# A two-layer hybrid decoder trunk on 8 cores: down sums opened before the last activation block, a third weight block on the oldest tiles, the spatial matmul moved to the end of its unit, and lags counted in matmul time

**Profiler page.** How to read it: one execution, slowest core, us unless ns; L and a number is a source line. 1 busy time by engine, 2 the same in 40 slices (tenths; PEclk the granted TensorE clock), 3 DMA queues, 4 the chain that set the end, 5 groups by cost and what they waited for, 6 DMA issues and landing times.

```text
span 3013.8 us, 46369 instructions; the slowest of 8 cores (3011.2 to 3013.8 us)
## 1 busy us (share of the span) xinstructions
PE 2865.8 (95%) x16251; PEld 1602.2 (53%) x16251; DVE 1408.5 (47%) x2592; ACT 787.5 (26%) x1312; POOL 461.4 (15%) x583
## 2 busy tenths in 40 slices
PE   4899999999989989999999999989998998999998
PEld 3455554544456645555455555454444664555545
DVE  5323235566677732223542323457667764232335
ACT  3210103433444321110331010235335332101022
POOL 2011100232232200110021110013222221101000
PEclk6899999999999999999999999999999999999999
DMA  9133330698677753442073241239875885433222
GB/s 182 26 35 43 36 42 1 64 88 73 73 69 71 70 56 29 48 38 29 1 77 36 25 53 16 36 42 82 79 84 49 80 81 45 45 39 36 20 52 85
DMA packets 445348, 160.95 MB, mean 53 GB/s; under 512 B 423268, under 2 KB 424548, under 8 KB 445092
## 3 DMA queue, kind: packets, MB, share of 16 engines
q0 software_dynamic: 433280, 136.35, 45.7%
q1 hardware_dynamic: 11440, 21.52, 3.3%
q10 hardware_dynamic: 404, 0.13, 0.0%
HBM read 285.54 MB, written 8.86 MB: 98 GB/s over the span
## 4 chain that ended last, share of the span: by engine, by line
PE 87%; DVE 6%; ACT 3%; issue 2%; DMA 1%; POOL 0%; DVEq 0%; ACTq 0%; POOLq 0%; SPq 0%
PE pb L215 86%; DVE n L206 3%; PE pb L218 1%; ACT L195 1%; DVE act L198 1%; DVE sq L198 1%; DMA ring<-ffn_w_down 1%; ACT sq L194 1%; DVE vb L198 1%; ACT L194 0%; ACT rs L195 0%; DMA xst<-x_prompt 0%; DVE vln L203 0%; ACT stmp L194 0%; DVE cv L206 0%
## 5 line engine op out<-in xcount | busy, mean ns | idle before, releaser
L215 PE MATMUL pb<-n,ring 128*128 128x384 bf16 (+2 forms) x10880 | 1935.3, 339 | 28.9 <-DVE n L206 18.4
L215 PEld LDWEIGHTS pb<-n,ring 128*128 128x128 bf16 x10880 | 1063.9, 98 | 866.9 <-issue 48.4
L198 DVE TENSOR_TENSOR act<-pb,stmp 128x512 bf16<-128x512 f32 (+2 forms) x440 | 258.3, 587 | 905.0 <-PE pb L215 817.0
L215 PE MATMUL pb<-act,ring 128*128 128x512 bf16 (+2 forms) x3520 | 631.5, 342 | 44.7 <-DVE act L198 43.2
L194 ACT ACTIVATE stmp<-pb 128x512 f32<-128x512 f32 (+2 forms) x440 | 224.9, 514 | 1328.2 <-PE pb L215 1279.8
L215 PEld LDWEIGHTS pb<-act,ring 128*128 128x128 bf16 x3520 | 347.6, 99 | 324.9 <-issue 55.7
L206 DVE SCALAR_TENSOR_TENSOR h<-pb,h 128x512 f32<-128x512 f32 (+2 forms) x560 | 326.4, 586 | 361.3 <-PE pb L215 360.0
L212 POOL DMA_DIRECT2D ring<-w_in x224 | 185.5, 834 | 631.3 <-PE pb L215 619.8
L212 POOL DMA_DIRECT2D ring<-ffn_w_gate x88 | 78.1, 888 | 1154.5 <-PE pb L215 1135.4
L194 ACT ACTIVATE sq<-h 128x1024 f32<-128x1024 f32 (+2 forms) x120 | 106.1, 889 | 251.9 <-DVE h L206 214.8
L206 DVE SCALAR_TENSOR_TENSOR n<-h,cv,rs 128x512 bf16<-128x512 f32 (+2 forms) x240 | 140.2, 641 | 28.5 <-ACT rs L194 28.5
(11 more groups left out here) (87 smaller groups left out, 1134.2 us busy)
## 6 DMA issues: line engine op xcount, KB each, us to landing
ring<-w_in POOLq DMA_DIRECT2D x224, 256.0 KB, 12.4
ring<-ffn_w_gate POOLq DMA_DIRECT2D x88, 256.0 KB, 5.9
ring<-ffn_w_up POOLq DMA_DIRECT2D x88, 256.0 KB, 7.2
ring<-ffn_w_down POOLq DMA_DIRECT2D x88, 256.0 KB, 10.8
xst<-x_prompt SPq DMA_DIRECT2D x16, 512.0 KB, 7.8
ring<-w_out POOLq DMA_DIRECT2D x32, 256.0 KB, 6.9
y_prompt<-ost SPq DMA_DIRECT2D x16, 512.0 KB, 2.6
bvbc<-b_in SPq DMA_DIRECT2D x4, 512.0 KB, 6.5
```

The source lines that it names most:

```text
L198: return lambda e: e.tensor_tensor(out=out, in0=in0, in1=in1, op=op)
L215: return lambda e: e.matmul(out, lhsT=lhsT, rhs=rhs, start=start, stop=stop)
```

**Timings so far.**

| what | value |
|---|---|
| time, median of 3 runs | 3017.23 us (3016.64 to 3018.21) |
| the profiled execution, its own time | 3014.85 us |
| its span, slowest core (all cores) | 3013.8 us (3011.2 to 3013.8) |
| PE (TensorE matmul) busy | 2865.8 us (95%), 16251 matmuls |
| DVE (VectorE) busy | 1408.5 us (47%) |
| ACT (ScalarE) busy | 787.5 us (26%) |
| mean granted TensorE clock | 0.979 |
| chain that ended last | PE 87%, DVE 6%, ACT 3%, issue 2%, DMA 1% |

**Computes.**

```python
def hybrid_layer(x, conv_buf, ...):
    h = x + 0.5 * swiglu(rms_norm(x, ffn1_norm), ffn1_w_gate, ffn1_w_up, ffn1_w_down)
    n = rms_norm(h, mix_norm)
    u, v, gate_b, gate_c, x_in, g_a, g_b = jnp.split(n @ w_in + b_in, SPLITS, axis=-1)
    u = gelu(u)
    v = layer_norm(gelu(v), v_ln_gain, v_ln_bias)
    y_a = chunk_spatial_gate(u, v, w_spatial, b_spatial)   # u * (tril(W_s) v + b), chunks of 128
    xc = concatenate([conv_buf, gate_c * x_in], axis=1)
    y_b = gate_b * conv3(xc, conv_w)
    m = sigmoid(g_a) * y_a + sigmoid(g_b) * y_b
    h = h + m @ w_out
    h = h + 0.5 * swiglu(rms_norm(h, ffn2_norm), ffn2_w_gate, ffn2_w_up, ffn2_w_down)
    return h, xc[:, -2:], v
# D_MODEL 1024, D_FF 2816, DEPTH 2; rms_norm of the last h gives y
```

**Patch.** In the last group of an FFN the first 4 down sums of a tile (2 while only 4 banks rotate) run their first 5 matmuls before any of them takes the sixth, which reads the last `act` block. In the first group three weight blocks instead of two run on tiles 0 and 1 before tiles 2 to 4. In the mixer's unit the spatial matmul and what reads it come after the six linears. The lags of the side queue are counted in estimated matmul nanoseconds instead of calls of `work`.

```diff
 def work(pe_ns, dve_ns, ahead=3000.0):
     sst["credit"] = min(sst["credit"] + pe_ns - dve_ns, ahead)
-    sst["since"] += 1
+    sst["since"] += pe_ns
     while side and sst["credit"] > 0 and sst["since"] >= side[0][1]:
         sst["credit"] -= pop()
...
-    ops += [("g", gi, j, t) for j in js[:2] for t in early]
-    ops += [("g", gi, j, t) for j in js[:2] for t in late]
-    js = js[2:]
+    ops += [("g", gi, j, t) for j in js[:3] for t in early]
+    ops += [("g", gi, j, t) for j in js[:3] for t in late]
+    js = js[3:]
...
-    push_sq(0, square, lag=1)
+    push_sq(0, square)
     if p:
-        push_sq(tt_ns(2 * sz), add, lag=1)
+        push_sq(tt_ns(2 * sz), add, lag=700)
...
-    push(0, rstd, lag=2)
+    push(0, rstd, lag=900)
     for c in range(8):
-        push_out(ti, stt_ns(sz), lambda c=c: out(c), lag=1 if c == 0 else 0)
+        push_out(ti, stt_ns(sz), lambda c=c: out(c), lag=1500 if c == 0 else 0)
...
+    def dmm(c, b, bR, j_from, j_to):
+        for jl in range(j_from, j_to):
+            sl = ds[jl][1]
+            P.emit("pe", i_mm(b[:, 0:sz], ring[:, sl, c * 128:(c + 1) * 128], act[:, jl, t0:t0 + sz], jl == 0, jl == nj - 1),
+                   reads=[wq.res[sl], actR[jl][ti]], writes=[bR], signal=(jl == nj - 1))
+
+    lead = {}
+    if lastg:
+        for c in range(4 if len(rot["main"]) == 8 else 2):
+            lead[c] = next_bank()
+            dmm(c, *lead[c], 0, nj - 1)
     for c in range(8):
-        b, bR = next_bank()
-        mm_group(b[:, 0:sz], bR,
-                 [(ring[:, s, c * 128:(c + 1) * 128], act[:, jl, t0:t0 + sz]) for jl, (_, s) in enumerate(ds)],
-                 [wq.res[s] for (_, s) in ds] + [actR[jl][ti] for jl in range(nj)])
+        if c in lead:
+            b, bR = lead[c]
+            dmm(c, b, bR, nj - 1, nj)
+        else:
+            b, bR = next_bank()
+            dmm(c, b, bR, 0, nj)
...
```

In the mixer's unit the block from `b, bR = next_bank()` of the spatial matmul to the product into `u` moves, word for word, from behind the first convolution tap to behind the product into `tb`:

```diff
 u, c, x_in linears; first tap on ACT
-spatial matmul (vln, wTb); zz; u = zz * u
 gate_b linear; taps 1 and 2; product into cv1
 g_a linear; Tanh into ta
 g_b linear; Tanh into tb
+tb = (tb + 1) * cv1
+spatial matmul (vln, wTb); zz; u = zz * u
 ta = (ta + 1) * u
-tb = (tb + 1) * cv1
 m = ta + tb
```

More of the change, by code:

```diff
@@ L714, in states @@
                 P.emit("dve", i_copy(S01[:, :, :, :].rearrange("p k c t -> p (k c t)"), b3[:, 0:256]), reads=[b3R], writes=[lsR])
[L716 to L719, removed]
+            push(0, mask, lag=40000)
+            push(700, flip, lag=8000)
+            push(2000, sums, lag=5000)
+            push(600, states, lag=5000)
         def sample_state(l):
@@ L735, in store @@
                     P.emit_dma("sp", i_dma(ncp[l, k, :].rearrange("(f p) -> p f", p=128), carry[:, l, :, k]), reads=[carR[l]])
-            push(700, lambda: part(0), lag=4)
+            push(700, lambda: part(0), lag=5000)
             push(700, lambda: part(1))
@@ L898, in mixer @@
                                    reads=xrd + [cvR], writes=[TR["cv1"]])
+                        b, bR = lin(sb__)
+                        for q in (1, 2):
+                            for a, e_, xx, xrd in taps:
+                                P.emit("dve", i_stt(cvt[:, a:e_], xx[q], cv[:, l, 56 + 8 * q + f:57 + 8 * q + f], cvt[:, a:e_], ALU.mult, ALU.add),
+                                       reads=xrd + [cvR, TR["cv1"]], writes=[TR["cv1"]])
+                        P.emit("dve", i_stt(cvt[:, 0:sz], b[:, 0:sz], cv[:, l, 16 + f:17 + f], cvt[:, 0:sz], ALU.add, ALU.mult),
+                               reads=[bR, TR["cv1"], cvR], writes=[TR["cv1"]])
+                        b, bR = lin(sga)
+                        P.emit("act", i_act(T["ta"][:, 0:sz], b[:, 0:sz], AF.Tanh, bias=hb[:, l, f:f + 1], scale=0.5),
+                               reads=[bR, cvR], writes=[TR["ta"]])
+                        b, bR = lin(sgb)
+                        P.emit("act", i_act(T["tb"][:, 0:sz], b[:, 0:sz], AF.Tanh, bias=hb[:, l, 8 + f:9 + f], scale=0.5),
+                               reads=[bR, cvR], writes=[TR["tb"]])
+                        P.emit("dve", i_stt(T["tb"][:, 0:sz], T["tb"][:, 0:sz], 1.0, cvt[:, 0:sz], ALU.add, ALU.mult),
+                               reads=[TR["tb"], TR["cv1"]], writes=[TR["tb"]])
                         b, bR = next_bank()
@@ L918, in mixer @@
                                reads=[TR["zz"], TR["u"]], writes=[TR["u"]])
[L919 to L931, removed]
                         P.emit("dve", i_stt(T["ta"][:, 0:sz], T["ta"][:, 0:sz], 1.0, T["u"][:, 0:sz], ALU.add, ALU.mult),
                                reads=[TR["ta"], TR["u"]], writes=[TR["ta"]])
-                        P.emit("dve", i_stt(T["tb"][:, 0:sz], T["tb"][:, 0:sz], 1.0, cvt[:, 0:sz], ALU.add, ALU.mult),
-                               reads=[TR["tb"], TR["cv1"]], writes=[TR["tb"]])
                         P.emit("dve", i_tt(m[:, f, mc:mc + sz], T["ta"][:, 0:sz], T["tb"][:, 0:sz], ALU.add),
@@ L1019, in epi_tile @@
                 pend = E["pend"]
-                push(0, trans, lag=2)
+                push(0, trans, lag=1500)
                 if len(pend) == 1:
                     push(1500, pend.pop(0))
-                push(500, stat, lag=2)
+                push(500, stat, lag=1500)
                 pend.append(outp)
```

**Effect.** Faster: a run takes 1.2% less time than it did.

The changed kernel takes 2978.17 us (median of 4 runs, 2975.5 to 2993.76) against 3016.93 us, 39 us less; the ratio is 0.9883, 95% interval 0.9847 to 0.9918, so about 1.2% less. Three runs lie between 2975.5 and 2980.7, the fourth at 2993.76, which widens the interval. In some executions of any of these kernels the cores of one die run at a lower clock and take longer, and such executions are left out of the times and ratios here.

A forecast was written before the change was run, and what follows sets the result against it. TensorE was taken to bound the kernel, busy 2865.8 of 3013.8 us with matmuls unchanged. Gains 36 + 16 + 4 + 3 - 5 = 54, less 3 held back, made 51 us, so 2966 us, 8 in 10 between 2948 and 2988.

The forecast's parts named there:

- waits for the last act block: Down sums in the last groups: matmuls needing no last block fill PE's waits, 36 of 43 us back.
- waits for n, by the third weight block: Where a phase begins before the last tile's norm is done: two more units on the oldest tiles give 16 us back.
- clock, at the boundaries from mixer to FFN: Between mixer and FFN: closing the idle holes, which went with clocks of 0.91 and 0.88, returns about 4 us.
- waits in the mixer, by the moved spatial matmul: Mixer: the spatial matmul last takes away waits like the 1.87 before the first one, 3 us over both layers.
- waits for ssq, the norm's sum, in `w_out` and just behind: In w_out: the spreading matmul comes one sum sooner after its total, DVE still behind, charged 5 us of new waits.
- waits for ssq in the FFNs' last groups: FFNs' last groups: the sum held no term for new ssq waits here; its 5 us charge named w_out.
- waits for ssq in the prologue: Prologue: 29.5 of the 39.8 us for ssq lie here, where everything is popped by force, and stay.
- weight loads that come later: Weight loads coming later relative to PE: 3 us held back from the gain of 54.
- The way to the slower side that the forecast named: w_out and down sums: early pieces put PE behind VectorE at 30 tiles, 3.9 us each, 3075 us; slower had chance 0.03.

**Why the prediction held, and where its sum was wrong.**

Forecast was 2966 us, 51 less, with a range of 2948 to 2988; measured were 2978, 39 less. Here is each term, in us gained, on the slowest core of each profile, whose spans differ by 34.1:

| term | forecast | measured |
|---|---|---|
| waits for the last act block | 36 | 37.6 |
| waits for n, by the third weight block | 16 | 10.9 |
| clock, at the boundaries from mixer to FFN | 4 | 5.3 of PE's busy time, wherever it arose |
| waits in the mixer, by the moved spatial matmul | 3 | 1.9 (11.2 gone, 9.3 new) |
| waits for ssq, the norm's sum, in `w_out` and just behind | -5 | -4.8 |
| waits for ssq in the FFNs' last groups | no term | -20.0 |
| waits for ssq in the prologue | 0 | 4.3 |
| weight loads that come later | -3 | nothing seen: PE waits for no weight transfer (1.5 before) |

The total held partly by luck: the 20.0 us that had no term were made up in part by things that the forecast had not either, the lags taking away the mixer's waits for rs and vb, and matmuls that ran faster outside the boundaries.

**The main cause: the early down sums.** Put alone into the kernel before, they gave 2970 us, a ratio of 0.984, or 48 us; the rest of the change added to them cost 8 us. PE's waits for the last act block fell from 43.2 us in 19 waits to 5.8 in three, and its busy time by 11.2 us, which together are the 48. The forecast, 36 of 43, rested on the 20 matmuls that can run ahead: 4.4 us at 512 columns, 3.3 at 384, 2.3 at 272. That reading was right. The longest waits were 1.8, 3.2 and 4.3 us at these sizes; nothing is left at 512 and 384 columns, and 1.9 us at each of three 272-column tiles.

The longest wait came from the norm of the previous tile, which stands in front of the last blocks on two engines, one after the other. Timeline of ACT in the kernel before, ahead of the 4.34 us wait at a 272-column tile:

```profile
560.19 1.28 ACT L195 ACT_TABLE_LOAD   x1 [1.05 <-PE pb L215]
561.49 0.58 ACT L195 ACTIVATE rs<-pb,epsb 128x384 f32<-128x384 f32 x1
562.16 0.52 ACT L194 ACTIVATE rs<-rs 128x384 f32<-128x384 f32 x1
562.70 1.28 ACT L194 ACT_TABLE_LOAD   x1
563.99 0.69 ACT L194 ACTIVATE stmp<-pb 128x272 f32<-128x272 f32 x2
```

A table load stands before the norm's Ln and another between its Exp and the next Silu (`stmp`), so the norm costs ScalarE 3.8 us (560.19 to 563.99) for 1.1 us of work, and the last Silus queue up behind. They are nevertheless through at 565.43, before PE has finished its last unit (565.67). What PE then waits for is VectorE, which writes the eight pieces of `n` in front of the last two products (start, us, what):

```profile
564.49 0.44 DVE L198 TENSOR_TENSOR act<-pb,stmp 128x272 bf16<-128x272 f32 x1 [4.41 <-ACT stmp L194]
564.85 2.73 DVE L206 SCALAR_TENSOR_TENSOR n<-h,cv,rs 128x384 bf16<-128x384 f32 x5
...
567.84 1.67 DVE L206 SCALAR_TENSOR_TENSOR n<-h,cv,rs 128x384 bf16<-128x384 f32 x3
569.43 0.43 DVE L198 TENSOR_TENSOR act<-pb,stmp 128x272 bf16<-128x272 f32 x1
```

```profile
570.00 8.59 PE L215 MATMUL pb<-act,ring 128*128 128x272 bf16 x48 [4.34 <-DVE act L198]
```

The eight pieces take 4.4 us, as long as the wait, and VectorE had been idle for 4.41 us before them, until ScalarE was back. The same order, with seven pieces of `n` in front of the last product, stands ahead of the 3.16 us wait of the first 384-column tile. The early sums change nothing in it; they give PE other work in the meantime. Whether the pieces of `n` would do better behind the last product was not tried.

The Trainium skill, "ScalarE: Activation LUTs", section "What ACT_TABLE_LOAD costs", gives about 1283 ns for the load and 1380 ns more for a drain; the trace agrees with the first (1.28) and shows nothing of the second: Ln starts 0.02 us after the first load ends, the second load 0.02 us after Exp, and the Silu 0.01 us after that load.

**The step that failed: no charge for waits for the norm's sum in the FFNs.** The forecast charged 5 us of new waits for ssq, all in `w_out`, where the spreading matmul comes one sum sooner. There they rose from 10.3 to 15.0 us, as charged. In the last groups of the first three FFNs, where the same lag brings it one unit sooner, the forecast put the term at nothing without a reason, and there 20.0 us arose where none had been, so outside the prologue they went from 10.3 to 35.0 in all. The way to the slower side that the forecast named, PE behind VectorE at all 30 tiles, came true in kind but not in size: 20 waits of 1.8 us on average instead of 30 of 3.9 (which was the longest for ssq outside the prologue; that for act was 4.3, not the same). The chain that led to a 2.80 us wait of the spreading matmul of a 384-column tile shows how it comes about (changed kernel; start, us, what):

```profile
538.46 0.56 DVE h L206
...
539.16 0.04 ACT sq L194
...
539.91 0.67 ACT stmp L194 x2
...
540.74 0.06 DVE act L198
...
541.10 0.96 DVE sq L198
...
542.15 0.57 DVE ssq L198
...
542.85 0.90 PE pb L215 x2
```

From the start of the last down sum's addition into `h` to the spreading matmul it is 4.4 us: the square, a Silu, a product, the sum of squares and the total, one after another over two engines. The last down sum itself ended at 536.3, but the addition came 2 us later, because VectorE had the sum of earlier squares in front of it and waited for ScalarE there. Its timeline just before:

```profile
535.94 1.02 DVE L206 SCALAR_TENSOR_TENSOR h<-pb,h 128x384 f32<-128x384 f32 x2
537.58 0.96 DVE L198 TENSOR_TENSOR sq<-sq,sq 128x768 f32<-128x768 f32 x1 [0.63 <-ACT sq L194]
```

The two units of 272 columns that PE has in the meantime are only 3.9 us of matmuls. Restoring the distance settles it: with the lag of the spreading matmul alone at 3500 instead of 900 the ssq waits outside the prologue were 7.1 us, and the kernel took 2965 us, 12 us less than the changed one. With all lags as in the kernel before, and the rest of the change kept, they were 10.1 us (36.3 in all, 26.2 of them in the prologue).

**The third block: two thirds of the size forecast, for a reason that was only half right.** The waits for n fell from 18.4 to 7.5 us, 11 where 16 were forecast: the first of them, at the start of layer 0, from 6.0 to 0.3, those at the two boundaries from mixer to FFN only from 6.0 to 3.6 each. The forecast argued that two more units on the oldest tiles, 7 us, cover a wait of 6.0, and that the quicker lags help. The units do not cover it by themselves: with three blocks and the old lags n stayed at 18.1 us, with the new lags and two blocks at 17.7. The pieces of the last tile's norm have to be popped in the units, which the lags bring about, and the units have to be there, which the block does. With the new lags kept, taking the block out cost 10 us (2988.3 us).

**The spatial matmul: wrong in sign.** The 3 us forecast for it were not there. In the changed kernel the waits of the mixer's linears (for cv, u, xg and c) were 13.7 us; with the matmul back in its old place they were 8.8, and the waits that the move was to remove (vb, mv) stayed away (0.4 us), so the new lags had removed them. Two runs with the old place took 2965.0 and 2968.0 us, some 10 us less. The kernels with the old lags point the same way: waits for cv of 9.9 us with the move and the third block, 2.4 without both. A unit's six linears in a row leave VectorE's and ScalarE's work on them no pause, and what was one wait at the spatial matmul becomes waits of linears for VectorE (1.47 and 1.79 us for cv); that is my reading of the timeline, not a thing a run isolated. Half of the 10 us are these waits; the cause of the rest stays open.

**The clock: the right number, by luck.** Forecast were 4 us back at the two boundaries between mixer and FFN, and PE's busy time fell by 5.3 us on the slowest core. But over the six cores with complete records it fell by 11.0 us on average, and with the early down sums alone, which leave the idle holes at the boundaries as they were, by 11.2. What closing the act waits gives back had no term in the forecast. The boundaries by themselves fit the 4: with three blocks in place of two, the new lags in both, the busy time was 4.5 us less on average, and what else the change added took about as much away again. The rows show where the first part comes from. In the kernel before, the 48 down matmuls of 272 columns behind the three waits of 4.3 us took 8.6, 8.6 and 8.3 us, at a granted clock of 0.64 from 569.5 to 578.5 us for the first. In the changed kernel the last 44 of them, behind waits of 1.66, took 6.9 us once and 5.3 twice, as here, at a clock of 1.00:

```profile
1518.71 5.26 PE L215 MATMUL pb<-act,ring 128*128 128x272 bf16 x44 [1.66 <-DVE act L198]
```

All 704 down matmuls of 272 columns together took 92.1 us before and 86.1 after. So closing a long wait gave more than its own length.

**What to carry to other kernels.**

When an in-order TensorE waits for the last operand of a sum, open several sums in banks of their own, run all of them up to that operand, and close them afterwards; size the lead by the longest wait in the trace, tile by tile. Pieces in a side queue need two distances, one from what they read and one to what reads them: making them leave earlier moves the wait to the first distance. Test the parts of a combined change apart: here one part alone (2970 us) was better than the four together (2978 us). What the early sums, the third block and the longer lag give with the spatial matmul in its old place was not run.

**What the runs showed of the hardware.**

The same wait had different prices on different cores. At the boundary from mixer to FFN of layer 0 in the changed kernel every core's PE is idle 3.6 us (16.4 of 20 us busy) in the window from 1060 to 1080 us, but the granted clock of that window differs. Cores 2 and 3 of the changed kernel:

```profile
1060.00:1080.00 20.00, 16.45 (x110) 10.57 (x108) 7.97 (x17) 6.32 (x11) 1.06 (x2) 1.00 0.17 27
```

```profile
1060.00:1080.00 20.00, 16.44 (x85) 9.31 (x84) 6.99 (x15) 5.84 (x9) 1.06 (x2) 0.83 0.16 25
```

Core 2 stayed at 2.4 GHz and has 110 matmuls in the window, core 3 spent part of it at 1.2 GHz and has 85. Over the eight cores it was 1.00 three times, 0.91 twice and 0.83 three times. With the early sums alone, the boundary from mixer to FFN of the second layer has waits of 3.88 and 6.03 us with two matmuls between them, and the 64 matmuls of 272 columns behind took 11.63 us, against 7.58 for 64 of them at full clock: 4 us on top of the wait. Here are the row and, from the changed kernel's FFN, the one at full clock:

```profile
2495.97 11.63 PE L215 MATMUL pb<-n,ring 128*128 128x272 bf16 x64 [6.03 <-DVE n L206]
```

```profile
543.57 7.58 PE L215 MATMUL pb<-n,ring 128*128 128x272 bf16 x64
```

On all eight cores of that run the granted clock of 2480 to 2510 us, which holds both waits, was 0.77. It fits that the changed kernel's cores spread over 14 us, with a mean clock of 0.984 on the slowest and 0.989 on the fastest, while those of the early sums alone lay within 4 us (2963.3 to 2966.9) at 0.982 to 0.984. The Trainium skill, "TensorE: Matmul & The Clock Gate", section "HAM oscillation — how this bites in real kernels", describes a kernel in which waits of PE throw the clock back and the next matmuls start slow; the trace agrees, with the 4 us here.
